# First chunks with the tiles inside, last chunks that release bank by bank, and sums of squares between products

**Profile.** One profiled execution on the slowest core, in us unless ns is written; L12 is line 12 of the kernel. 1 busy time (PEld: TensorE's weight loads), 2 busy tenths in 40 slices (PEclk: granted clock), 3 DMA queues, 4 the chain that ended last, 5 costly groups with the idle time before them and its releaser, 6 DMA issues.

```text
span 2067.6 us, 28397 instructions
## 1 busy us (share of the span) xinstructions
PE 1943.8 (94%) x11844; PEld 1679.8 (81%) x11844; DVE 989.4 (48%) x1126; ACT 758.5 (37%) x918; POOL 111.7 (5%) x106
## 2 busy tenths in 40 slices
PE   7999998899987999889999899999989989989998
PEld 6989896798986878767887788887867777989997
DVE  5545475554556426663324422223344565554453
ACT  5334435333445324154222412222234435343342
POOL 3000201200022000000000100000010000000000
PEclk9999999999998999999999899999989989999998
DMA  8996386498433312002232233322233211546651
GB/s 253 318 311 231 122 287 261 126 330 259 179 123 126 102 61 93 4 1 64 100 102 82 61 102 96 87 101 102 91 112 116 86 37 62 183 123 184 183 183 41
DMA packets 288753, 283.44 MB, mean 137 GB/s; under 512 B 8760, under 2 KB 265669, under 8 KB 282515
## 3 DMA queue, kind: packets, MB, share of 16 engines
q1 hardware_dynamic: 287312, 279.56, 42.6%
q0 software_dynamic: 1120, 2.46, 0.4%
q10 hardware_dynamic: 227, 0.06, 0.0%
HBM read 280.84 MB, written 1.07 MB: 136 GB/s over the span
## 4 chain that ended last, share of the span: by engine, by line
PE 86%; DVE 7%; ACT 4%; POOL 2%; issue 1%; DMA 0%; SPq 0%; DVEq 0%; ACTq 0%
PE PS L1490 25%; PE PS L1491 24%; PE PS L1492 24%; PE PS L1564 2%; PE PS L1556 2%; PE PS L1958 1%; PE PS L1812 1%; PE PS L1908 1%; PE PS L1946 1%; PE PS L1921 1%; POOL X L537 1%; DVE WLO L936 1%; ACT PB L850 1%; POOL SQ L521 1%; DVE RT L974 1%
## 5 line engine op out<-in xcount | busy, mean ns | idle before, releaser
L1490 PE MATMUL PS<-AHI,WHI 128*128 128x256 f32 (+1 forms) x2480 | 809.5, 326 | 49.2 <-DVE ALO L1202 23.0
L1491 PE MATMUL PS<-ALO,WHI 128*128 128x256 f32 (+1 forms) x2480 | 793.4, 320 | 0.0
L1492 PE MATMUL PS<-AHI,WLO 128*128 128x256 f32 (+1 forms) x2480 | 792.7, 320 | 0.0
L936 DVE TENSOR_TENSOR WLO<-RAW,WHI 128x2048 fp32r<-128x2048 f32 x210 | 485.2, 2311 | 445.9 <-ACT WHI L582 445.9
L1490 PEld LDWEIGHTS PS<-AHI,WHI 128*128 128x128 f32 x2480 | 484.6, 195 | 121.1 <-issue 51.1
L1491 PEld LDWEIGHTS PS<-ALO,WHI 128*128 128x128 f32 x2480 | 486.8, 196 | 30.3 <-issue 1.4
L1492 PEld LDWEIGHTS PS<-AHI,WLO 128*128 128x128 f32 x2480 | 486.1, 196 | 29.3
L582 ACT ACTIVATE WHI<-RAW 128x2048 fp32r<-128x2048 f32 x210 | 400.4, 1908 | 289.3 <-PE PS L1492 271.4
L1490 PE MATMUL PS<-SHI,WHI 128*128 128x256 f32 (+1 forms) x704 | 218.2, 310 | 2.3 <-DVE HB L1467 2.3
L1491 PE MATMUL PS<-SLO,WHI 128*128 128x256 f32 (+1 forms) x704 | 217.9, 310 | 0.0
L1492 PE MATMUL PS<-SHI,WLO 128*128 128x256 f32 (+1 forms) x704 | 217.9, 309 | 0.0
(11 more groups left out here) (248 smaller groups left out, 1712.7 us busy)
## 6 DMA issues: line engine op xcount, KB each, us to landing
RAW<-in_w_in_dram SPq DMA_DIRECT2D x98, 512.0 KB, 4.4
MRAW<-in_w_mod_dram SPq DMA_DIRECT2D x48, 1024.0 KB, 6.7
RAW<-in_ffn_w_gu_dram SPq DMA_DIRECT2D x88, 512.0 KB, 7.5
RAW<-in_w_gate_up_dram SPq DMA_DIRECT2D x88, 512.0 KB, 4.9
RAW<-in_ffn_w_down_dram SPq DMA_DIRECT2D x44, 512.0 KB, 4.2
RAW<-in_w_down_dram SPq DMA_DIRECT2D x44, 512.0 KB, 3.9
RAW<-in_w_out_dram SPq DMA_DIRECT2D x24, 512.0 KB, 4.4
RAW<-in_w_o_attn_dram SPq DMA_DIRECT2D x16, 512.0 KB, 3.9
```

Source lines behind the costliest of these rows:

```text
L936: dve.tensor_tensor(WLO[:, c % RING, :], RAW[:, c % RING, :], WHI[:, c % RING, :].bitcast(F32), ALU.subtract)\
L1490: pe.matmul(out, whi, xhi, start=first, stop=False, skip_group_check=shared)
L1491: pe.matmul(out, whi, xlo, start=False, stop=False, skip_group_check=shared)
L1492: return pe.matmul(out, wlo, xhi, start=False, stop=last, skip_group_check=shared)
```

**Old kernel.**

| | us |
|---|---|
| median of 3 runs | 2069.59 |
| the profiled execution, its time | 2069.35 |
| its span | 2067.6 |
| TensorE busy | 1943.8 (94%) |
| VectorE busy | 989.4 (48%) |
| ScalarE busy | 758.5 (37%) |
| GpSimd busy | 111.7 (5%) |
| TensorE's wait for the rests of the merged tiles (L1442) | 6.8 in 2 waits, longest 4.2 |
| TensorE's wait for the rests of the branch's inputs (L980) | 12.1 in 12 waits, longest 4.1 |
| TensorE's wait for ScalarE's squares (L620) before a sum (L1564) | 10.0 in 4 waits, longest 4.5 |
| eight sums of 256 columns at 233.34 (16 passes) | 3.67 |
| mean granted TensorE clock | 0.965 |

**Reference program.**

```python
f = swiglu(rms_norm(h, ffn1_pre_g[i]), ffn1_w_gu[i], ffn1_w_down[i])
h = h + 0.5 * rms_norm(f, ffn1_post_g[i])
...
h = h + rms_norm(att, attn_post_g[i])
...
gate = jax.nn.sigmoid(rms_norm(h, ple_pre_g[i]) @ w_ple_gate[i])
e = p[i] @ w_ple_proj[i]
h = h + rms_norm(gate * e, ple_post_g[i])
...
merged = g_attn * (attn_out @ w_o_attn) + g_hyena * (hyena_out @ w_o_hyena)
return merged @ w_out
...
x = x + gate1 * x_mix
x = x + gate2 * swiglu_2(modulate(rms_norm_2(x, norm_ffn[layer]), shift2, scale2),
                         w_gate_up[layer], w_down[layer])
return rms_norm_2(x, norm_final)
```

**Patch.**

- A first chunk with a `ready` (its inputs come tile by tile) loops over k outside and its output tiles inside; before, output tile 0 took all k, then tile 1. `by_halves` does the same in each half.
- In the last chunk of each down stage TensorE signals each finished PSUM bank (`acc0` ... ), and the reader (squares of ScalarE, updates of VectorE) waits for its bank. TensorE puts the sums of squares of earlier banks between the products, one or two banks behind.
- The last chunks of b1_out, ple_gate and out carry two or four sums of squares between their two output tiles (`between`). In out of layer 0, tile 0 is signalled by itself (`out_half`).
- In ple_gate the sum of the norm before it (norm_sum_added) stands after chunk 1, before it stood after chunk 0.
- The merged tiles 0 to 5 are split into AHI2 and ALO2 while the last attention chunk of the merge runs; the last turn of mix is taken out of its loop.
- Squares on ScalarE are issued in two groups around a weight split in b1_out and out.

```diff
@@ -347,6 +347,15 @@
 ...
             return PS[:, m, :] if n == TB else PS[:, m // 2, m % 2 * TX:m % 2 * TX + TX]
+        def acc_ready(eng, stage, inst, m, n):
+            banks = KT if n == TB else KT // 2
+            b = m if n == TB else m // 2
+            if b < banks - 1:
+                eng.wait_ge(S(f"acc{inst}"), b + 1)
+            else:
+                eng.wait_ge(S("pe_done"), FIRST[stage] + FT // 2)
         def stat_row(n_norm, t):
@@ -613,9 +622,9 @@
 ...
                    .then_inc(S("n_std"), 1)
-            def squares(src, dst, ready):
-
-                for k in range(KT):
+            def squares(src, dst, ready, ks=range(KT)):
+                for k in ks:
                     ready(k)
@@ -663,8 +672,7 @@
 ...
                 down(f + "_dn", inst, HB1, SHI1, TX)
-                act.wait_ge(S("pe_done"), FIRST[f + "_dn"] + FT // 2)
-                squares(lambda k: acc(k, TX), lambda k: SQ1[:, k, :], lambda k: None)
+                squares(lambda k: acc(k, TX), lambda k: SQ1[:, k, :], lambda k: acc_ready(act, f + "_dn", inst, k, TX))
                 norm_std(post, 2)
@@ -705,9 +713,11 @@
 ...
                 act.wait_ge(S("mod_used"), 31)
-                for j in range(4):
-                    split_w(None, FIRST["b1_out"] + j + AHEAD)
-                squares(lambda k: FB[:, k, :], lambda k: SQ1[:, k, :], lambda k: act.wait_ge(S("f_ev"), k // 2 + 1))
+                for part in range(2):
+                    for j in (range(3), range(3, 4))[part]:
+                        split_w(None, FIRST["b1_out"] + j + AHEAD)
+                    squares(lambda k: FB[:, k, :], lambda k: SQ1[:, k, :], lambda k: act.wait_ge(S("f_ev"), k // 2 + 1),
+                            range(4 * part, 4 * part + 4))
                 norm_std(3, 2)
@@ -734,10 +744,10 @@
 ...
                 return MOD[:, layer, first + k, v:v + 1]
-            def modulated(n_norm, inst, which, shift, t, ready):
+            def modulated(n_norm, inst, which, shift, t, ready, squared=0):
                 n = P * t
-                squares(lambda k: X[:, k, 0:n], lambda k: SQ2[:, k, 0:n], ready)
+                squares(lambda k: X[:, k, 0:n], lambda k: SQ2[:, k, 0:n], ready, range(squared, KT))
                 if t == 4:
@@ -893,19 +903,24 @@
 ...
                 mix(None, 0)
-                with act.Fori(0, 3) as i:
+                with act.Fori(0, 2) as i:
                     mix(i, 1)
-                act.wait_ge(S("pe_done"), FIRST[f"out{layer}"])
-                act.wait_ge(S("merge"), 12 * (layer + 1))
+                mix(None, 3)
+                act.wait_ge(S("pe_done"), FIRST[f"out{layer}"] - 1)
                 for k in range(KT):
+                    act.wait_ge(S("merge"), 12 * layer + (9 if k < 6 else 12))
                     act.activation(AHI2[:, k, 0:nt], MG[:, k, 0:nt], ACT.Copy).then_inc(S("mg_hi"), 1)
-                for j in range(4):
-                    split_w(None, FIRST[f"out{layer}"] + j + AHEAD)
-
                 t = nt // P
 ...
                 xo0 = 2 * KT * layer
-                modulated(9 + 2 * layer, 1 + 2 * layer, 1, 24, t, lambda k: act.wait_ge(S("xo"), xo0 + per * (k + 1)))
+                def updated(k):
+                    act.wait_ge(S("xo"), xo0 + per * (k + 1))
+                for j in range(3):
+                    split_w(None, FIRST[f"out{layer}"] + j + AHEAD)
+                squares(lambda k: X[:, k, 0:nt], lambda k: SQ2[:, k, 0:nt], updated, range(4))
+                split_w(None, FIRST[f"out{layer}"] + 3 + AHEAD)
+                modulated(9 + 2 * layer, 1 + 2 * layer, 1, 24, t, updated, 4)
                 inst = 2 + layer
@@ -1419,6 +1434,12 @@
 ...
                     split_w(None, FIRST[f"oh{layer}"] + j + AHEAD)
+                def merged_lo(ks):
+                    for k in ks:
+                        dve.wait_ge(S("mg_hi"), KT * layer + k + 1)
+                        dve.tensor_tensor(ALO2[:, k, 0:nt], MG[:, k, 0:nt], AHI2[:, k, 0:nt].bitcast(F32), ALU.subtract)\
+                           .then_inc(S("mg_lo"), 1)
                 def mix(i, m):
@@ -1428,19 +1449,21 @@
 ...
                     split_w(i, c + 1 + AHEAD)
-                    split_w(i, c + 2 + AHEAD)
+                    if m == 3:
+                        merged_lo(range(6))
+                    else:
+                        split_w(i, c + 2 + AHEAD)
                     dve.wait_ge(S("gate"), lin(i, 2, 8 * layer + 2 * m + 2))
 ...
                 mix(None, 0)
-                with dve.Fori(0, 3) as i:
+                with dve.Fori(0, 2) as i:
                     mix(i, 1)
-                for k in range(KT):
-                    dve.wait_ge(S("mg_hi"), KT * layer + k + 1)
-                    dve.tensor_tensor(ALO2[:, k, 0:nt], MG[:, k, 0:nt], AHI2[:, k, 0:nt].bitcast(F32), ALU.subtract)\
-                       .then_inc(S("mg_lo"), 1)
+                mix(None, 3)
+                merged_lo(range(6, KT))
+                split_w(None, FIRST[f"out{layer}"] + 1)
                 def gated_update(src, m, gate, sem):
@@ -1451,8 +1474,11 @@
 ...
                     split_w(None, c + AHEAD)
-                    dve.wait_ge(S("pe_done"), c + 1)
                     for t in range(2):
+                        if j == 3 and t == 0 and layer == 0:
+                            dve.wait_ge(S("out_half"), 1)
+                        else:
+                            dve.wait_ge(S("pe_done"), c + 1)
                         gated_update(ring2(j, nt)[:, t, :], 2 * j + t, 16, "xo")
@@ -1468,8 +1494,8 @@
 ...
                 down(f"dn{layer}", inst, HB2, SHI2, SLO2, nt)
-                dve.wait_ge(S("pe_done"), FIRST[f"dn{layer}"] + FT // 2)
                 for m in range(KT):
+                    acc_ready(dve, f"dn{layer}", inst, m, nt)
                     gated_update(acc(m, nt), m, 40, "xd")
@@ -1499,14 +1525,24 @@
 ...
                 pe.wait_ge(S("lo_done"), lin(i, 3, c + 1))
-            def by_columns(i, c, outs, hi, lo, n, k_tiles=KT, width=2 * P, ready=None):
+            def by_columns(i, c, outs, hi, lo, n, k_tiles=KT, width=2 * P, ready=None, between=None):
                 chunk_ready(i, c)
+                if ready:
+                    one_bank = n == TX and len(outs) == 2
+                    for k in range(k_tiles):
+                        ready(k)
+                        for t, out in enumerate(outs):
+                            last = product(out, *weights(c, t, k, width), hi[:, k, 0:n], lo[:, k, 0:n],
+                                           k == 0 and not (one_bank and t), k == k_tiles - 1, shared=True)
+                    last.then_inc(S("pe_done"), 1)
+                    return
                 for t, out in enumerate(outs):
                     for k in range(k_tiles):
-                        if ready and t == 0:
-                            ready(k)
                         last = product(out, *weights(c, t, k, width), hi[:, k, 0:n], lo[:, k, 0:n], k == 0, k == k_tiles - 1)
+                    if between and t == 0:
+                        between(last)
                 last.then_inc(S("pe_done"), 1)
@@ -1515,15 +1551,18 @@
 ...
                     g = slice(TX * half, TX * half + TX)
-                    for t, out in enumerate(outs):
-                        for k in range(KT):
-                            if t == 0:
-                                pe.wait_ge(S(sem), before + k + 1)
+                    for k in range(KT):
+                        pe.wait_ge(S(sem), before + k + 1)
+                        for t, out in enumerate(outs):
                             last = product(out[:, g], *weights(c, t, k, 2 * P), hi[:, k, g], lo[:, k, g],
 ...
                 last.then_inc(S("pe_done"), 1)
-            def down(stage, inst, shi, slo, n):
+            def down(stage, inst, shi, slo, n, n_norm, squared):
+                lag = 2 if n == TB else 1
+                per_bank = 1 if n == TB else 2
                 def body(i, j, c):
@@ -1534,7 +1573,13 @@
 ...
                                            slo[:, j % RING, kk, 0:n], start, end and kk == 1, shared=True)
-                    last.then_inc(S("pe_done"), 1)
+                        if end and (m + 1) % per_bank == 0:
+                            b = m // per_bank
+                            last.then_inc(S(f"acc{inst}" if m < KT - 1 else "pe_done"), 1)
+                            if b >= lag:
+                                norm_sums(n_norm, n_stat(n_norm), squared, range(per_bank * (b - lag), per_bank * (b - lag + 1)))
+                    if not end:
+                        last.then_inc(S("pe_done"), 1)
                     if inst == 1 and i is None and j == 1:
@@ -1557,12 +1602,16 @@
 ...
                     last.then_inc(S("mod_used"), 1)
-            def norm_sums(n_norm, t, src):
-
-                for k in range(KT):
+            def n_stat(n_norm):
+                return 4 if n_norm in (8, 9, 10) else 2
+            def norm_sums(n_norm, t, src, ks=range(KT)):
```

(40 more changed lines are left out.)

**After the run.** The edit saved 1.4% of the run time.

The changed kernel took 2039.51 us, the median of 4 runs (2036.15 to 2042.88), beside 2069.4 us before on the same chip: 29.9 us less, a ratio of 0.9857 with a 95% interval of 0.9841 to 0.9873. It ended faster than the range of 2046 to 2063 us. The profiled execution was the fastest of the four: span 2034.4 us against 2067.6, so its trace has 33.2 us to account for.

A forecast was written before the change was run, and what follows sets the result against it. TensorE was taken to bound the kernel, busy 1943.8 of 2067.6 us. Five terms summed to a gain of 17.4 us, less 2 for slower clocks in first chunks and later starts: 2054 us, range 2046 to 2063.

The forecast's parts named there:

- the price of that order: First chunks, k outside: two products instead of nine after the last input; 2.3 us each for two stages, 2.5 others: 7.
- 2 us off for slower clocks: Deduction from the summed gain of 17.4 us, for slower clocks in first chunks and later starts.
- The merged tiles split early: Merged tiles in block 2: TensorE idles 6.8 us in two waits for them, to become 1.7 less.
- The moved sum in the gate stage: Last gate stage of first block: chunk 1 goes ahead of the sum waiting for GpSimd's squares; gain 4 us.
- The end of the kernel: After the last product: 3.32 us idle and eight sums of 6.65 us, six moved inside the last chunk; gain 4.7.
- The first down stage of block 2: Gains 2 us after its end, but the first sum stalls TensorE about 2 behind VectorE's weight split: zero.
- other last chunks gain nothing: Remaining last chunks: hardly any idle time ahead of their sums, so no gain from moving sums between products.

**Why the prediction was wrong.**

The change was predicted at 2054 us (2046 to 2063) and took 2039.5: the direction was right, and half the gain was missed.

**The main cause of the gain is the loop order of the first chunks, 19 to 21 of 29.9 us by the medians.** In a stage's first chunk the inputs arrive one by one after a norm. In the old order ("tiles outside") the whole second output tile is left when the last input lands, in the new one ("tiles inside") two products. With the old order put back into the changed kernel it took 2059.27 us (19 us of the gain lost, by the gains over the kernel before on each chip); with the new order alone in the kernel before it took 2049.19 us, 20.9 us faster. Runs of one kernel lie up to 9 us apart here, so these are sizes. The traces put the order at less: the six stages named below that begin with such a chunk became 16.4 us shorter in all, of the 33.2 traced.

**The step that failed is the price of that order, 7 us in the prediction.** It took a product at the full-clock 0.35 us, counted 2.3 us in each of two stages, and 2.5 together for all others because adders or weight splits would bind next. Two things were wrong in it.
- The second pass did not run at full clock. With the old order the granted clock stood at 1.2 GHz through most of the chunk, and a product cost 0.64 us. In layer 1's first projection the time from the last input to the chunk's end was 5.55 us and became 1.03: 2.5 us are products moved ahead, and about 2.0 are the clock. With the idle wait ahead of this chunk filled by other matmuls, the old order still needed 5.31 us and the new one 1.03, and the clock fell within the chunk in the old order alone. So the wait ahead does not account for the difference, and the gaps between the inputs, with one product in each, were enough to bring the lower clock. The prediction took 2 us off for slower clocks; the sign was wrong, as denser work got the clock back sooner. The clock's slices stood in the page before, but at 52 us each they blur a dip such as the 13.6 us at 0.50 in the first chunk of block 2's first gate-and-up.
- The others gave more than the two, 9.8 us against 6.6. The second gate-and-up of block 1 became 3.26 us shorter, layer 1's projections 3.29, the projection of block 1's attention 1.8 (from its first product to the start of its last chunk 51.36 us became 49.52), the last gate-and-up 1.39, beside 2.82 and 3.75 for the two stages that take both halves, x and then the context (layer 0's projections and gate-and-up). What bound next took back only 0.8 to 1.2 us of what the first chunks of the first three of these stages had gained.

**The merged tiles split early: counted 1.7, measured 4.6.** TensorE's two waits for them shrank by 1.54 and 1.05 us, about as argued; missed was the clock. In layer 0 it fell for 3.5 us in the first output chunk behind 4.18 us of idle time, behind 2.64 us it didn't, and that chunk took 11.22 instead of 12.73 us with TensorE busy throughout in both. The loop order did not do this: that output stage took 54.94 us with the old order put back and 56.47 with the new order alone. In layer 1 the first output chunk gained 1.5 us likewise, and the last chunk with the norm behind it lost 0.9 again, as TensorE's wait for the norm grew from 4.2 to 4.7 us. No run undid the early split alone.

**The moved sum in the gate stage: counted 4, measured about nothing.** With that stage's sums as before the kernel took 2038.26 us, no slower, and the stretch 63.31 us instead of 63.07; before the change it was 62.75. That the chunk behind the sum could start earlier held: 4.2 us. Missed was what hangs on the sum: reciprocal and gates came later by the chunk that now went first, 8.4 us long at a clock of 0.67, and TensorE paid it all back, 2.23 us of it in one wait at chunk 3.

**The end of the kernel: counted 4.7, traced 5.6,** but for another reason in part, so that this term came near by luck. The 6.65 us for the eight last sums was a reading at 1.2 GHz. With the down stages' last chunks as before, the same sums took 3.72 us, and the kernel 2039.7 us: no measurable loss. Of the 5.6 us, 2.7 belong to the banks released singly.

**The first down stage of block 2: counted zero, traced 0.6 us slower;** that the stall and the gain nearly cancel held to within that. That other last chunks gain nothing held, but for 0.8 us in the second down stage of block 1 and the 0.9 lost in layer 1's output stage.

**Some 5 us came in code that the change doesn't touch.** Layer 1's hyena projections and attention took 3.75 us less, with the lower clock at other moments: a mean of 0.71 over the 30 us in the middle before, 0.88 over 28 after. Block 1's attention took 1.4 us less behind its projection (54.8 became 53.4), but a kernel with the same code up to there took 54.8. Of eight kernels traced, four took 122.2 to 122.3 us in layer 1's stretch and four, the one before among them, 125.9 to 126.0. Only kernels with both the new order and the early split were in the quick group. But each was traced once, the three changed kernels of the slow group in one of their slower executions, and three of the quick group in their fastest. Whether the change or the execution decides it stays open, and so does how much of the 33.2 us traced is the clock's place in time.

**What to carry to other kernels.**

When inputs arrive one by one, do all the work that each allows before waiting for the next: what counts is the work left after the last input, and here the denser work also got the clock back sooner. Price what is left at the clock that the timeline shows there, from two neighbouring starts of the same instruction, not at the kernel's mean. Before putting work ahead of a small sum, follow what hangs on the sum; and a time that was read at the lower clock may shrink by itself.

**What the runs showed of the hardware.**

- Gaps between products were enough to lower TensorE's clock: in layer 1's first projection with the idle wait ahead filled, products of 0.36 us on inputs 0.7 to 2.4 us apart (idle gaps of at most 1.74 us) started at 2.4 GHz and fell to 1.2 GHz 5.3 us into the chunk; with two products per input the clock did not fall. The Trainium skill's "TensorE: Matmul & The Clock Gate", section "HAM oscillation — how this bites in real kernels", tells of kernels whose waits between bursts of matmuls make each burst start cold; by that rule, the trace agrees for the kernel before: behind waits of up to 4.2 us, two first chunks (layer 1's first projection, block 2's first gate-and-up) begin at 0.50.
- Filling the wait of about 4.2 us ahead of a first chunk with idle work removed the dip in the chunks with two products per input (granted clock 1.00 in projection 1, 0.67 and then 1.00 without). It was worth 1.2 us in the one chunk whose inputs come quickly, and nothing there with one product per input. In total the filled kernel, 2036.61 us (2036.46 to 2041.53), can't be told from the changed one, 2039.51 (2036.15 to 2042.88).
- The same eight sums behind the same 3.32 us of idle time took 6.65, 5.12 and 3.72 us in three kernels (before; with the new order alone; changed, with the down stages as before). In the first the lower clock lay over nearly all of them, in the third over none.
- The rest of one weight chunk took VectorE 2.29 us, and 3.0 on average beside GpSimd's adds.
